# The last four weight tiles of a streamed transformer layer, requested in the order in which they are multiplied

**Profile.** The page is one execution under the profiler, slowest core; times in us unless marked ns, Lnnn a source line. Parts: engine busy times, 40 slices in busy tenths (PEclk is TensorE's granted clock), DMA queues, the critical chain, the costliest instruction groups (busy, mean ns, idle before and its releaser), DMA issues.

```text
span 325.3 us, 5221 instructions; the slowest of 8 cores (319.3 to 325.5 us)
## 1 busy us (share of the span) xinstructions
PE 307.4 (94%) x1931; PEld 233.4 (72%) x1931; DVE 204.7 (63%) x416; ACT 177.9 (55%) x338; POOL 32.6 (10%) x69
## 2 busy tenths in 40 slices
PE   8799899999999999999999999999899999999871
PEld 5476388898888689999996685996455666566530
DVE  2534877864688746567669978876748676831025
ACT  3567347746663444545558773677559966631012
POOL 3002960011010200502000000000000000000000
PEclk9799999999999999999999999999999999999978
DMA  6999882330634281229486999979999999999931
GB/s 131 291 289 312 302 264 86 136 126 29 229 131 129 87 299 25 112 75 346 163 249 245 307 311 349 331 250 289 313 355 339 345 304 315 340 352 328 343 126 32
DMA packets 21574, 76.32 MB, mean 235 GB/s; under 512 B 2411, under 2 KB 2539, under 8 KB 21549
## 3 DMA queue, kind: packets, MB, share of 16 engines
q1 hardware_dynamic: 21469, 75.73, 70.6%
q0 software_dynamic: 80, 0.26, 0.3%
HBM read 75.72 MB, written 0.26 MB: 234 GB/s over the span
## 4 chain that ended last, share of the span: by engine, by line
PE 77%; DMA 12%; DVE 5%; ACT 2%; SPq 1%; issue 1%; ACTq 0%
PE bank L1546 19%; PE bank L1548 19%; PE bank L1547 19%; PE bank L1847 7%; DMA more_m<-stream 6%; PE bank L1579 5%; DMA h<-own 4%; PE bank L1590 3%; DMA raw<-stream 3%; DVE w_l L549 2%; PE bank L1916 1%; PE bank L1653 1%; PE bank L1654 1%; SPq L632 1%; PE bank L1620 1%
## 5 line engine op out<-in xcount | busy, mean ns | idle before, releaser
L549 DVE TENSOR_TENSOR w_l<-raw,w_h 128x1024 fp32r<-128x1024 f32 x42 | 51.0, 1231 | 13.2 <-ACT w_h L543 13.0
L543 ACT ACTIVATE w_h<-raw 128x1024 fp32r<-128x1024 f32 x42 | 42.9, 1049 | 4.8 <-PE bank L1548 2.7
L1546 PE MATMUL bank<-w_h,a_l 128*66 128x512 f32 x94 | 38.6, 411 | 1.4 <-DVE a_l L1338 1.2
L1547 PE MATMUL bank<-w_l,a_h 128*66 128x512 f32 x94 | 37.0, 393 | 0.0
L1548 PE MATMUL bank<-w_h,a_h 128*66 128x512 f32 x94 | 36.9, 393 | 0.0
L1546 PE MATMUL bank<-w_h,x_l 128*128 128x256 f32 x128 | 36.8, 287 | 0.0
L1548 PE MATMUL bank<-w_h,x_h 128*128 128x256 f32 x128 | 35.9, 281 | 0.0
L1547 PE MATMUL bank<-w_l,x_h 128*128 128x256 f32 x128 | 35.9, 281 | 0.0
L549 DVE TENSOR_TENSOR w_l<-more,w_h 128x1024 fp32r<-128x1024 f32 x23 | 27.7, 1220 | 8.4 <-ACT w_h L543 8.4
L1546 PE MATMUL bank<-x_h,w_l 128*128 128x512 f32 x64 | 26.6, 415 | 0.0
L1548 PE MATMUL bank<-x_h,w_h 128*128 128x512 f32 x64 | 25.4, 397 | 0.0
(11 more groups left out here) (253 smaller groups left out, 675.1 us busy)
## 6 DMA issues: line engine op xcount, KB each, us to landing
raw<-stream SPq DMA_DIRECT2D x71, 512.0 KB, 9.0
more<-stream SPq DMA_DIRECT2D x36, 512.0 KB, 11.8
more_f<-stream SPq DMA_DIRECT2D x12, 512.0 KB, 16.0
more_m<-stream SPq DMA_DIRECT2D x12, 512.0 KB, 17.6
k_s<-stream SPq DMA_DIRECT2D x4, 512.0 KB, 13.2
raw<-stream SPq DMA_DIRECT2D x6, 256.0 KB, 7.1
lg<-stream SPq DMA_DIRECT2D x2, 512.0 KB, 16.0
pr<-stream SPq DMA_DIRECT2D x2, 512.0 KB, 16.9
```

What stands on the lines that cost most here:

```text
L543: nc.scalar.activation(cut_slot(c)[0], entry(r), ACT.Copy).then_inc(rounded, 1)
L549: nc.vector.tensor_tensor(o_l, entry(r), o_h.bitcast(F32), ALU.subtract).then_inc(split, 1)
L1546: nc.tensor.matmul(o, sl, mh, start=start, stop=False)
L1547: nc.tensor.matmul(o, sh, ml, start=False, stop=False)
```

**Timings so far.**

| | us |
|---|---|
| median of 3 runs | 329.5 |
| lowest, highest | 329.34, 331.78 |
| the profiled execution | 328.01 |
| its span on core 2 | 325.3 |
| spans of the eight cores | 319.3 to 325.5 |
| TensorE busy on core 2 | 307.4 (94%) |
| VectorE busy on core 2 | 204.7 (63%) |
| ScalarE busy on core 2 | 177.9 (55%) |

**Computes.**

```python
def conv_glu_ffn(a, w_up, conv_w, conv_b, w_down):
    ...
    return (jax.nn.silu(gc) * u) @ w_down

h = h + conv_glu_ffn(rmsnorm(h, g_ffn[l]), w_up[l], conv_w[l], conv_b[l], w_down[l])
return rmsnorm(h, g_final)
```

**Change tried.** The line that exchanged two of the last four entries is taken out. The stream's last four entries were steps 18, 20, 19, 21 of the down projection; now they are 18, 19, 20, 21. The order of the matmuls is the same. The entry of step 19 goes into the buffer that the entry of step 20 had, and the other way round; the host lays out the stream accordingly.

```diff
     for c in [c for c in range(5, NW) if c != k3]:
         order += {W_IN + 2: [("ms", 0)], W_IN + 3: [("ms", 1)], W_IN + 4: [("mT", 0)], W_IN + 5: [("mT", 1)]}.get(c, [])
         order.append(("w", c))
-    order[-3:-1] = order[-2:-4:-1]
     return order
```

**Effect.** Run time went down by 0.53%.

The changed kernel takes 327.1 us (median of 20 runs), the kernel before 329.11 us (median of 20 runs beside them). The ratio is 0.9947 with a 95% interval of 0.9924 to 0.9971, so it is faster by about 1.7 us (0.53% of 329.1), and the interval reaches from 1.0 to 2.5 us. The profiled execution took 326.6 us; the spans of its cores are 320.2 to 324.0 us.

The account below looks back on a forecast made before the run. The prediction took weight loads to bound the kernel at the end of the stream. Moving the closing chain up by about 1.3 us gave 329.5 - 1.3 = 328.2 us, expected between 327.2 and 329.7 us.

Parts of the forecast that it names:

- Bound by loads at the end, one landing won: Last down-projection entries: TensorE waits on weight loads; step 19 starts one landing spacing, about 1.28 us, after step 18's start.
- No new wait: Step 20 would start at 312.3 us, 1.58 us behind step 19, after its own entry landed at about 311.9 us.
- the 6.2 us behind the wait: Core 2, from step 19's start at 311.98 us to the last group's end; predicted to move up by about 1.3 us.
- its one way to end slower: Closing steps: TensorE's granted clock falls, 6.2 us double, time near 334.4 us; slower by over 1% had chance 0.02.

**Why the prediction was right in time, and what it left out.**

**The main cause.** Of the last four weight entries of the down projection (steps 18 to 21), that of step 19 was requested third and used second. TensorE idled 1.5 to 2.8 us for it at the end of the kernel, and on five of eight profiled cores its granted clock fell behind that idle time (to 0.52 from 312 to 315 us on core 2), so that the last three steps took 6.2 us in place of 4.5. Requested second, the entry is waited for 0.2 to 0.5 us, and the clock stayed up behind that wait on all eight cores of the profile. The kernel went from 329.11 to 327.1 us, ratio 0.9947 (0.9924 to 0.9971). With the wait alone put back into the changed kernel the ratio to before was 0.9984 (0.9953 to 1.0015); with the old order kept and the wait filled with useless matmuls, which hold the clock up and start nothing earlier, it was 0.9963 (0.9942 to 0.9984).

**Bound by loads at the end, one landing won: right.** The prediction had TensorE wait for each of the last entries, let step 19 begin 1.28 us (one spacing of landings) behind step 18, and took that spacing as the gain. Step 19 now began 1.27 to 1.54 us behind step 18, against 2.55 to 3.84 us before. Over the eight cores of one profile each, the mean idle time in front of step 19 went from 1.95 to 0.29 us, and new waits in front of steps 20 and 21 cost 0.45 us in the mean (what 19 to 21 take beyond 4.49 us), so 1.2 us were won net. On core 1 of the changed kernel, where TensorE waited for all four, the entries landed in the order of their requests, near 307.6, 309.2, 311.7 and 312.9 us. The Trainium skill, "DMA: Bandwidth & Descriptors", section "Queues, rings and completion order", states that descriptors are consumed in ring order on each engine, and warns that whole transfers need not complete in the order of issue; the trace agrees with the first, in that the same entry requested one place earlier is waited for 1.66 us less, and no run here shows the second.

**No new wait: wrong, by little.** The prediction let step 20 begin 1.58 us behind step 19 and so behind the landing of its own entry. That 1.58 us was read at the lower clock. At full clock step 20 began 0.88 us behind step 19 on core 0 of the kernel before (311.47 against 310.59), less than the 1.28 us to the next landing, so a wait was to be expected. On core 1 after the change, where the entry of step 20 landed 2.5 us behind that of step 19, step 20 waits 0.61 us, and step 21 0.19 us.

**The step that was wrong: the 6.2 us behind the wait were taken as a fixed time that only moves.** The prediction moved the stretch from the start of step 19 to the last matmul, 6.2 us, as a whole. It even asked what would happen if the clock fell there, and made it its one way to end slower, with the 6.2 us doubled to 12.4. But the clock had fallen in the kernel before: 0.52 from 312 to 315 us on core 2, just behind an idle time of 1.46 us and three shorter ones. What the change does to the clock is a gain, 1.7 us (6.2 - 4.5) on a core where it had fallen; five of eight cores make 1.1 us in the mean. With the 1.2 us of the waits that is 2.3 us, the amount by which the mean time from the start of step 18 to the end of step 21 fell in these two profiles (8.6 to 6.3 us). The Trainium skill, "TensorE: Matmul & The Clock Gate", section "What's actually happening", names two levels for this gate, half and full clock; the trace agrees, with 0.50 from 309 to 312 us on core 3 of the kernel before and 1.00 on the cores that kept it.

**The time.** 328.2 us were forecast from 329.5; with the measured ratio, 329.5 us become 327.8. The forecast gain of 0.4% lies inside the measured interval (0.29 to 0.76%), so its size is not refuted. That the sum came so near is in part luck: it holds nothing for the clock, while filling the wait, which starts nothing earlier, won 1.2 us, and the change on the same chip 2.0 us, so that some 0.8 us are left for the earlier start in place of 1.3. The split is not sharp, since the intervals overlap.

The time fell by 1.7 us, and by 2.0 us when it was measured again, less than the 2.3 us of the two profiles. The profile before had more cores with a fallen clock than is usual. When measured again, 55% of the cores of the kernel before had a mean granted clock of 0.991 or less, over 25 executions; with the filled wait it was 15% and with the change 18%, by falls elsewhere in the kernel. So the closing steps cost the clock on some 36 to 40% of the cores, an estimate from the differences of these shares, which makes 0.6 to 0.7 us in the mean over the cores in place of 1.1. The time is that of the slowest core, and in the kernel before that was one with a low clock in 23 of the 25 executions; that the filled wait wins more than this mean fits that.

**What to carry to other kernels.**

Where transfers are what TensorE waits for, request them in the order in which they are used, the last ones above all: nothing behind them can hide the wait. A wait of TensorE costs more than its length when the clock falls behind it, so compare the durations of equal matmuls before and behind a gap, and on several cores, before taking them as fixed. Where the gap can't be closed, matmuls that compute nothing can hold the clock up: here 1.5 us of them won 1.2 us of 326.8, with 0.5 to 1.9 us in the interval.

**What the runs showed of the hardware that was not expected.**

Idle times of 1.4 to 2.8 us sometimes cost the clock and sometimes did not, and not by their length alone: with the wait put back, core 1 idled 2.84 us and ran its last steps in 4.52 us, while core 0 idled 1.37 us, after 0.99 us in front of step 18, and needed 6.10 us. What decides it was not settled. Where the clock fell the three steps cost the same 1.6 to 1.7 us more on every core, and the clock came back while they ran: 0.52 from 312 to 315 us and 0.91 from 315 to 318 on core 2 of the kernel before, whose last group took the 1.89 us of full clock again.
